# Moving prompt units by a phase and turning one phase's pages last in the attention stage of a YOCO step

## The chip, the cores and the metric

One core of one Trainium2 chip runs the whole program, in fp32 data with matmul operands split where more is needed. The metric is the device time of one execution in microseconds; lower is better. TensorE is PE, VectorE is DVE, ScalarE is ACT, GpSimd is POOL, and SyncE (SP) issues the large loads.

## The reference

The reference is one inference step of a decoder with two layers: a Conformer convolution layer, then a layer of stick-breaking attention, each followed by a gated ConvFFN. Only the attention matters here:

```python
z = jnp.einsum('bqhd,bkhd->bhqk', qb, kb) * scale + bias_f
causal = s_pos[None, :] < t_pos[:, None]
log_one_minus = jnp.where(causal, jax.nn.log_sigmoid(-z), 0.0)
after = lax.cumsum(log_one_minus, axis=3, reverse=True) - log_one_minus
w = jnp.where(causal, jnp.exp(jax.nn.log_sigmoid(z) + after), 0.0)
o = jnp.einsum('bhqk,bkhd->bqhd', w, vb)
```

It runs for one prompt of 1024 tokens (16 heads of 64) and for 8 sequences of 4 new tokens, each with 4096 cached keys and values in 32 pages of 128 rows, found by a page table. The kernel forms the weights as sigmoid(z) times the running product of sigmoid(-z) from the last key backwards.

## The kernel before, in words

The attention stage (`mix_pe`, `mix_act`, `mix_dve`, `mix_sp`, `mask_pool`) interleaves two jobs by hand, over 132 phases (`PHASES`):

- **Pages.** 256 pages of cached keys, two to a phase (`pages_turned`). PE turns a page of K by eight 128x128 transposes (`page_half_turned`, L2223: half 0 into one PSUM bank, half 1 into the next). ACT copies half 0 into `kt` (L2380), DVE half 1 (L2462). Four pages are a chunk; at every odd phase `page_scores` (L2236, 32-column tiles) scores one. ACT takes two sigmoids of it (`rests` L2386, `betas` L2391), DVE scans (L2473) and multiplies (L2482, `ws`), PE turns the weights (`page_weights_turned`, L2245), ACT copies them (L2397, `wT`), and `page_outputs` (L2259, 32-column tiles) multiplies by V, two pages a phase, four phases after they were turned.
- **Prompt units.** 96 units (`ATT`: pair of heads, query tile i, key block kc), each 128 to 512 keys wide. A unit scored in phase p (`prompt_scores`, L2274, tiles of 64 rows) gets its sigmoids on ACT (`rest` L2408, `beta` L2418, two heads each), scans on DVE (`rem` L2507) in the same phase, the product (`wq` L2519) in the next, is turned in phase p + 2 (`prompt_weights_turned`, L2284, copied by ACT, `wt` L2428) and multiplied by V at the end of that phase (`prompt_outputs`, L2293). Per pair of heads the 12 widths are 128, 256, 384 | 512, 128, 512 | 256, 512, 384 | 512, 512, 512; the bars part the four groups of three. Where a unit is the last of a pair of query tiles, DVE in phase p + 3 copies the accumulated outputs out and clears them (`prompt_finished`, L2527 and L2530), and PE waits for that in `outputs_free` before it adds any output to that bank. That is at units 1, 3, 7 and 11 of the twelve.

Phases come in fours. Before, a unit is scored in the phases with p % 4 of 0, 1 and 2. All turned blocks (page halves, prompt halves, chunks) take four PSUM banks in rotation; a turn may start when the bank that was filled four turns ago has been read (`bank_read`).

Each engine runs its own list in the order of the code, so the order in `mix_pe`, `mix_act` and `mix_dve` is what sets the work. For a phase PE does: turns, `prompt_scores`, the wait of `outputs_free`, `page_outputs`, `page_scores`, `prompt_outputs`. After the loop PE goes on with the output projection (`attention_product`, L1132), of which pieces lie in the last phases.

Of the kernel before, what the change touches and what calls it, by code (L numbers as in the profile page):

```python
# [63 lines left out]
def yoco_step(nc, ins, outs):  # L64
# [180 lines left out]
    with ExitStack() as ctx:  # L245
# [1807 lines left out]
        NU = len(ATT)  # L2053
# [5 lines left out]


        def unit_scored(p):
            if p >= 0 and p % 4 < 3 and 3 * (p // 4) + p % 4 < NU:
                return 3 * (p // 4) + p % 4
            return None

        def pages_turned(p):
            return (2 * p, 2 * p + 1) if 0 <= p < NPG // 2 else ()

        def chunk_scored(p):
            return p // 2 if p >= 0 and p % 2 == 1 and p // 2 < NCH else None  # L2070
# [1 line left out]

        turns, turn_order = {}, []
        for p in range(PHASES):
            pages, unit, chunk = pages_turned(p), unit_scored(p - 2), chunk_scored(p - 3)
            order = [("page", pages[0], 0)] if pages else []
            if unit is not None:
                order.append(("prompt", unit, 0))
            if pages:
                order.append(("page", pages[0], 1))  # L2080
            if chunk is not None:
                order.append(("pages", chunk))
            if pages:
                order += [("page", pages[1], 0), ("page", pages[1], 1)]
            if unit is not None:
                order.append(("prompt", unit, 1))
            for task in order:
                if task[0] != "page":
                    turns[task] = len(turns)
                turn_order.append(task)  # L2090
# [113 lines left out]
        def mix_pe(pe):  # L2204
# [104 lines left out]

            pe.wait_ge(s_wn, 1)  # L2310
            for p in range(PHASES):
                pages, turned, summed = pages_turned(p), unit_scored(p - 2), chunk_scored(p - 3)
                if pages:
                    page_half_turned(pages[0], 0)
                if turned is not None:
                    prompt_weights_turned(turned, 0)
                if pages:
                    page_half_turned(pages[0], 1)
                if summed is not None:
                    page_weights_turned(summed)  # L2320
                if pages:
                    page_half_turned(pages[1], 0)
                    page_half_turned(pages[1], 1)
                if turned is not None:
                    prompt_weights_turned(turned, 1)
                if p == 0:
                    outputs_opened()
                if p >= PHASES - 4 and p < PHASES - 1:
                    j = p - PHASES + 4
                    attention_product(pe, 0, 2 * j, 2 * j + 2)  # L2330
                if unit_scored(p) is not None:
                    prompt_scores(unit_scored(p))
                outputs_free(p)
                for x in pages_turned(p - 4):
                    page_outputs(x)
                if chunk_scored(p) is not None:
                    page_scores(chunk_scored(p))
                if turned is not None:
                    prompt_outputs(turned)

            attention_product(pe, 0, 6, KB)
            attention_product(pe, 1, 0, KB)
# [31 lines left out]
        def mix_act(act):  # L2374
            def page_copied(x):
                c, m = x // CP, x % CP
                act.wait_ge(s_th, 2 * x + 1)
                if c >= 1 and m == 0:
                    act.wait_ge(s_sc, c)
                nc.scalar.copy(kt[:, 0:4, m * P:(m + 1) * P], PS[:, turn_bank("page", x, 0), :].rearrange("p (a s) -> p a s", a=4)).then_inc(s_ka, 1)  # L2380

            def page_rests(c):
                act.wait_ge(s_sc, c + 1)
                if c >= 1:
                    act.wait_ge(s_r, c)
# [24 lines left out]

            def prompt_betas(u):
                pr, i, kc = ATT[u]
                w = keys_of(i, kc)
                for hh in range(2):
                    h = 2 * pr + hh
                    if u >= 1:
                        act.wait_ge(a_w, 2 * (u - 1) + hh + 1)
                    nc.scalar.activation(beta[hh][:, 0:w], PS[:, 4 + hh, 0:w], ACT.Sigmoid,  # L2418
                                         bias=sbias[:, h:h + 1]).then_inc(a_sg, 1)

            def prompt_weights_placed(u, hh):
                w = keys_of(*ATT[u][1:])
                act.wait_ge(t_full, turns["prompt", u, hh] + 1)
                if u == 0:
                    kbuf_stored(act)
                if u >= 1:
                    act.wait_ge(a_pv, u)
                nc.scalar.copy(wt[hh][:, 0:w], PS[:, turn_bank("prompt", u, hh), 0:w]).then_inc(t_read, 1)  # L2428

            q_done(act)  # L2430
            w_o_split(act)
            tok_all_stored(act)
            for p in range(PHASES):
                pages, turned, summed = pages_turned(p), unit_scored(p - 2), chunk_scored(p - 3)
                if pages:
                    page_copied(pages[0])
                if turned is not None:
                    prompt_weights_placed(turned, 0)
                if chunk_scored(p - 1) is not None:
                    page_betas(chunk_scored(p - 1))  # L2440
                if summed is not None:
                    page_weights_placed(summed)
                if pages:
                    page_copied(pages[1])
                if turned is not None:
                    prompt_weights_placed(turned, 1)
                if unit_scored(p) is not None:
                    prompt_rests(unit_scored(p))
                    prompt_betas(unit_scored(p))
                if chunk_scored(p) is not None:  # L2450
                    page_rests(chunk_scored(p))
                for k in ATT_BLOCKS.get(p, ()):
                    attention_high(act, k)


        def mix_dve(dve):
# [84 lines left out]
            for p in range(PHASES):  # L2541
                pages, scored, done = pages_turned(p), chunk_scored(p - 1), pages_turned(p - 5)
                if unit_scored(p - 3) is not None:
                    prompt_finished(unit_scored(p - 3))
                if done and done[1] % PAGES == PAGES - 1:
                    own_heads(done[1] // PAGES)
                if pages:
                    page_copied(pages[0])
                if scored is not None:
                    page_remainders(scored)  # L2550
                if pages:
                    page_copied(pages[1])
                if unit_scored(p - 1) is not None:
                    for hh in range(2):
                        prompt_weights(unit_scored(p - 1), hh)
                if scored is not None:
                    page_weights(scored)
                if unit_scored(p) is not None:
                    prompt_remainders(unit_scored(p))
                for k in ATT_BLOCKS.get(p, ()):  # L2560
                    attention_low_first(dve, k)
# [268 lines left out]
```

## Time and profile before

| | us |
|---|---|
| median of 3 runs (lowest, highest) | 3095.6 (3095.36, 3097.46) |
| the profiled execution's own time | 3093.14 |
| its span in the profile | 3091.2 |
| PE busy | 3053.9 (99%) |
| DVE busy | 1967.8 (64%) |
| ACT busy | 1374.9 (44%) |
| attention stage and the first two products behind it, 1466.2 to 2211.4 | 745.2 |

The page gives busy time by engine, the chain of work that ended last with its share by line, and the costliest groups. A number after L is a line of the kernel. In the chain of waits a piece is "start, length, what"; "issue" in it is time in which PE waited for something that no record names. In a timeline a number in brackets is the idle time just before the piece.

### The profile page before, as it was taken

How to read it: one execution, taken by the hardware profiler on the slowest of the kernel's cores; microseconds unless marked ns; L12 is line 12 of the kernel's file. 1: busy time of each engine (PE TensorE's matmuls, PEld its weight loads, DVE VectorE, ACT ScalarE, POOL GpSimd, SP SyncE). 2: the span in 40 equal slices, each digit the busy share in tenths (PEclk: the TensorE clock that was granted, in tenths of full speed). 3: DMA queues.
4: the chain of work that ended last, by engine and by line, in shares of the span. 5: the costliest groups of instructions: out<-in, count | busy, mean ns of one | idle time of the engine just before them, and what ended most of it. 6: DMA issues, size and time to landing. Idle time of an engine off the chain costs nothing.

```text
span 3091.2 us, 59913 instructions
## 1 busy us (share of the span) xinstructions
PE 3053.9 (99%) x23618; PEld 2591.5 (84%) x23618; DVE 1967.8 (64%) x2953; ACT 1374.9 (44%) x2349; POOL 211.5 (7%) x391
## 2 busy tenths in 40 slices
PE   8999999999999999999999999999999999999998
PEld 7987888888999998998666666666788888899998
DVE  6998677644655345533877877877567763565522
ACT  5445633233333333323767777777543233333322
POOL 0212000000000002221111110011000000000000
PEclk9999999999999999999999999999999999999999
DMA  4222233333333335647999999999623333333232
GB/s 130 80 77 82 82 89 95 96 106 113 107 93 89 96 104 182 193 145 226 358 390 383 382 382 385 389 394 371 231 86 92 96 94 111 110 110 89 84 109 86
DMA packets 482233, 534.47 MB, mean 173 GB/s; under 512 B 22129, under 2 KB 400362, under 8 KB 481752
## 3 DMA queue, kind: packets, MB, share of 16 engines
q1 hardware_dynamic: 467254, 482.90, 46.3%
q0 software_dynamic: 14608, 47.55, 4.6%
q8 instruction: 189, 3.10, 0.4%
q14 instruction: 90, 0.74, 0.1%
q10 hardware_dynamic: 92, 0.19, 0.0%
HBM read 486.84 MB, written 33.89 MB: 168 GB/s over the span
## 4 chain that ended last, share of the span: by engine, by line
PE 87%; DVE 8%; ACT 2%; issue 2%; DMA 1%; SPq 0%; DVEq 0%; POOL 0%; ACTq 0%; POOLq 0%
PE PS L1132 59%; PE PS L2223 8%; PE PS L2259 4%; PE PS L2236 4%; DVE mT L935 4%; PE PS L2274 3%; PE PS L2284 2%; PE PS L2293 2%; DVE wlo L363 1%; PE PS L2245 1%; PE PS L652 1%; ACT whi L358 1%; PE PS L1774 1%; PE PS L696 0%; PE PS L1005 0%
## 5 line engine op out<-in xcount | busy, mean ns | idle before, releaser
L363 DVE TENSOR_TENSOR wlo<-raw,whi 128x1024 fp32r<-128x1024 f32 (+1 forms) x368 | 442.0, 1201 | 572.4 <-ACT whi L358 559.4
L358 ACT CAST whi<-raw 128x1024 fp32r<-128x1024 f32 (+1 forms) x368 | 379.3, 1031 | 951.7 <-PE PS L1132 911.5
L1132 PE MATMUL PS<-xfh,whi 128*128 128x512 f32 (+2 forms) x2240 | 621.5, 328 | 0.8 <-DVE wlo L363 0.5
L1132 PE MATMUL PS<-xfh,wlo 128*128 128x512 f32 (+2 forms) x2240 | 618.9, 327 | 0.0
L1132 PE MATMUL PS<-xfl,whi 128*128 128x512 f32 (+2 forms) x2240 | 617.9, 327 | 0.0
L1132 PEld LDWEIGHTS PS<-xfh,whi 128*128 128x128 f32 x2240 | 378.9, 188 | 40.7 <-issue 3.6
L1132 PEld LDWEIGHTS PS<-xfl,whi 128*128 128x128 f32 x2240 | 379.3, 188 | 36.8 <-issue 0.5
L1132 PEld LDWEIGHTS PS<-xfh,wlo 128*128 128x128 f32 x2240 | 378.4, 188 | 36.3
L1132 PE MATMUL PS<-pA,whi 128*128 128x272 f32 (+1 forms) x1536 | 332.5, 324 | 0.0
L2223 PE MATMUL PS<-ident,kr 128*128 128x128 f32 x2048 | 276.7, 276 | 0.5 <-ACT kt L2380 0.5
L2223 PEld LDWEIGHTS PS<-ident,kr 128*128 128x128 f32 x2048 | 225.9, 140 | 46.8 <-issue 45.9
L1132 PEld LDWEIGHTS PS<-pA,whi 128*128 128x128 f32 x1536 | 241.2, 188 | 23.0 <-issue 0.5
L2462 DVE COPY kt<-PS 128x512 f32<-128x512 f32 x256 | 170.3, 678 | 99.9 <-PE PS L2223 99.5
L1132 PE MATMUL PS<-pA,wlo 128*128 128x272 f32 (+1 forms) x768 | 206.5, 323 | 0.0
L1580 DVE TENSOR_SCALAR cv<-gx,fT 128x512 f32<-128x512 f32 (+1 forms) x132 | 49.4, 403 | 197.9 <-issue 191.4
L2380 ACT COPY kt<-PS 128x512 f32<-128x512 f32 x256 | 152.3, 596 | 48.4 <-PE PS L2223 45.5
L1584 DVE SCALAR_TENSOR_TENSOR cv<-gx,fT,cv 128x512 f32<-128x512 f32 (+1 forms) x264 | 142.5, 581 | 3.1
L935 DVE SCALAR_TENSOR_TENSOR mT<-u,vec,mT 128x513 f32<-128x513 f32 (+1 forms) x203 | 135.9, 745 | 4.3 <-ACT mT L842 4.3
L1522 ACT ACTIVATE gel<-cv 128x512 f32<-128x512 f32 (+1 forms) x88 | 56.8, 646 | 183.8 <-DVEq L1591 183.8
L1132 PEld LDWEIGHTS PS<-pA,wlo 128*128 128x128 f32 x768 | 127.9, 188 | 11.7
L2259 PE MATMUL PS<-vr,wT 128*32 128x256 f32 x2048 | 136.8, 385 | 0.3
L2236 PE MATMUL PS<-kt,qst 128*32 128x512 f32 x1024 | 122.2, 594 | 5.5 <-issue 4.0
(355 smaller groups left out, 4926.2 us busy)
## 6 DMA issues: line engine op xcount, KB each, us to landing
kr<-in_cache_k SPq DMA_DIRECT2D x256, 512.0 KB, 6.5
vr<-in_cache_v SPq DMA_DIRECT2D x256, 512.0 KB, 6.3
raw<-in_ffn_w_gate SPq DMA_DIRECT2D x88, 512.0 KB, 3.7
raw<-in_ffn_w_up SPq DMA_DIRECT2D x88, 512.0 KB, 3.7
raw<-in_ffn_w_down SPq DMA_DIRECT2D x64, 512.0 KB, 3.9
raw<-in_ffn_w_down SPq DMA_DIRECT2D x32, 384.0 KB, 3.3
raw<-in_conv_w_glu SPq DMA_DIRECT2D x16, 512.0 KB, 4.1
raw<-in_conv_w_out SPq DMA_DIRECT2D x16, 512.0 KB, 4.0
```

The source lines that it names most:

```text
L358: nc.scalar.copy(whi[b][:, 0:blocks_of(t), :], raw[t % RAWS][:, 0:blocks_of(t), :]).then_inc(w_hi, 1)
L363: nc.vector.tensor_tensor(wlo[t % RAWS][:, 0:n, :], raw[t % RAWS][:, 0:n, :], whi[b][:, 0:n, :].bitcast(F32), ALU.subtract).then_inc(w_lo, 1)
L935: glu_then(nc.vector.scalar_tensor_tensor(out=d, in0=src, scalar=w, in1=d, op0=ALU.mult, op1=ALU.add))
L1132: mm = nc.tensor.matmul(PS[:, s + c, 0:c1 - c0], stationary(wt, t, kw + k), x(k0 + k)[:, c0:c1], start=start and k == 0 and wt is whi and ...
L1584: then(nc.vector.scalar_tensor_tensor(out=d, in0=win(j), scalar=tap, in1=s_, op0=ALU.mult, op1=ALU.add))
L2223: mm = nc.tensor.transpose(PS[:, bank, j * P:(j + 1) * P], kr[slot][:, a * P:(a + 1) * P], ident[:])
L2236: mm = nc.tensor.matmul(PS[32 * g:32 * g + 32, 2, :], qst[:, c // SEQ_CHUNKS, a, :], kt[:, a, :], start=e == 0, stop=e == 1, skip_group_ch ...
L2259: mm = nc.tensor.matmul(PS[32 * g:32 * g + 32, 3, 0:256], wT[c % 2][:, m, 32 * g:32 * g + 32], vr[slot][:, 256 * g:256 * g + 256], start=F ...
L2274: mm = nc.tensor.matmul(PS[:, 4 + hh, 0:w], qp[pr % 2][r, i * P:(i + 1) * P], kp[pr % 2][r, 512 * kc:512 * kc + w], start=True, stop=True)
L2284: mm = nc.tensor.transpose(PS[:, bank, j * P:(j + 1) * P], wq[hh][:, j * P:(j + 1) * P], ident[:])
L2380: nc.scalar.copy(kt[:, 0:4, m * P:(m + 1) * P], PS[:, turn_bank("page", x, 0), :].rearrange("p (a s) -> p a s", a=4)).then_inc(s_ka, 1)
L2462: nc.vector.tensor_copy(kt[:, 4:8, m * P:(m + 1) * P], PS[:, turn_bank("page", x, 1), :].rearrange("p (a s) -> p a s", a=4)).then_inc(s_kd, 1)
```

## The change

Prompt units are scored in the phases with p % 4 of 1, 2 and 3 instead of 0, 1 and 2. In the phases with p % 4 == 2 from 6 to 126 (31 of them, `turns_last`) PE runs first the page outputs, then the prompt scores, then the two pages' turns; such a phase has no prompt unit and no chunk to turn. A chunk scored at p % 4 == 3 is turned two phases later instead of three. ACT and DVE lists follow: in such a phase ACT does `page_betas`, `prompt_rests`, both page copies, then `prompt_betas`; DVE copies both page halves after `page_weights`. Two of the last phases carry three blocks of the projection each, in place of three phases with two. `own_heads` gets a wait for the prompt outputs.

```diff
         def unit_scored(p):
-            if p >= 0 and p % 4 < 3 and 3 * (p // 4) + p % 4 < NU:
-                return 3 * (p // 4) + p % 4
+            if p >= 0 and p % 4 > 0 and 3 * (p // 4) + p % 4 - 1 < NU:
+                return 3 * (p // 4) + p % 4 - 1
             return None
+
+        def turns_last(p):
+            return p % 4 == 2 and 4 <= p < NPG // 2
+
+        def chunk_turned(p):
+            return chunk_scored(p - 3) if p % 4 == 0 else chunk_scored(p - 2) if p % 4 == 1 else None
...
-                if p >= PHASES - 4 and p < PHASES - 1:
-                    j = p - PHASES + 4
-                    attention_product(pe, 0, 2 * j, 2 * j + 2)
...
+                if p in (PHASES - 3, PHASES - 2):
+                    j = p - PHASES + 3
+                    attention_product(pe, 0, 3 * j, 3 * j + 3)
+                if turns_last(p):
+                    outputs_free(p)
+                    for x in pages_turned(p - 4):
+                        page_outputs(x)
+                    if unit_scored(p) is not None:
+                        prompt_scores(unit_scored(p))
+                    for x in pages:
+                        page_half_turned(x, 0)
+                        page_half_turned(x, 1)
...
+                if turns_last(p):
+                    if chunk_scored(p - 1) is not None:
+                        page_betas(chunk_scored(p - 1))
+                    if unit_scored(p) is not None:
+                        prompt_rests(unit_scored(p))
+                    for x in pages:
+                        page_copied(x)
+                    if unit_scored(p) is not None:
+                        prompt_betas(unit_scored(p))
+                    continue
...
                 if done and done[1] % PAGES == PAGES - 1:
+                    if unit_scored(p - 3) is not None:
+                        dve.wait_ge(a_pv, unit_scored(p - 3) + 1)
                     own_heads(done[1] // PAGES)
-                if pages:
+                if pages and not turns_last(p):
                     page_copied(pages[0])
...
                 if scored is not None:
                     page_weights(scored)
+                if turns_last(p):
+                    for x in pages:
+                        page_copied(x)
```

On PE, before, from the end of a phase with p % 4 == 1 into the next (the pages in `kr_165` and `kr_166` are those of p = 6; L2223 turns a page, L2284 and L2245 turn weights, L2274 is a prompt score, L2259 page outputs, L2236 a chunk's scores, L2293 prompt outputs):

```order
L2274 MATMUL PS<-kp_160,qp_161 128x256 x2
L2259 MATMUL PS<-vr_173,wT_140 32x256 x4
L2259 MATMUL PS<-vr_174,wT_140 32x256 x4
L2236 MATMUL PS<-kt,qst 32x512 x8
L2223 MATMUL PS<-ident,kr_165 128x128 x4
L2284 MATMUL PS<-ident,wq_182 128x128
L2223 MATMUL PS<-ident,kr_165 128x128 x4
L2245 MATMUL PS<-ident,ws 128x128 x4
L2223 MATMUL PS<-ident,kr_166 128x128 x8
L2284 MATMUL PS<-ident,wq_183 128x128
L2274 MATMUL PS<-kp_160,qp_161 128x384 x2
```

The same place now (L2229 turns a page, L2290 weights, L2280 is a prompt score, L2265 page outputs, L2242 a chunk's scores):

```order
L2265 MATMUL PS<-vr_163,wT_141 32x256 x4
L2265 MATMUL PS<-vr_164,wT_141 32x256 x4
L2280 MATMUL PS<-kp_160,qp_161 128x256 x2
L2229 MATMUL PS<-ident,kr_165 128x128 x8
L2229 MATMUL PS<-ident,kr_166 128x128 x8
L2229 MATMUL PS<-ident,kr_167 128x128 x4
L2290 MATMUL PS<-ident,wq_182 128x128
L2229 MATMUL PS<-ident,kr_167 128x128 x4
L2229 MATMUL PS<-ident,kr_168 128x128 x8
L2290 MATMUL PS<-ident,wq_183 128x128
L2280 MATMUL PS<-kp_160,qp_161 128x384 x2
L2265 MATMUL PS<-vr_171,wT_141 32x256 x4
```

The page outputs stand right behind the prompt outputs of the phase before, and ten turned blocks now follow one prompt score without a break.

On ACT, now, the same two phases, for a unit of 256 keys (L2403 and L2408 are a chunk's sigmoids, L2425 and L2435 a unit's, L2397 copies a turned page half, L2445 a turned prompt half):

```order
L2403 ACTIVATE rests<-PS,nb 128x512
L2408 ACTIVATE betas<-PS,pb 128x512
L2425 ACTIVATE rest_178<-PS,nsb 128x256
L2425 ACTIVATE rest_179<-PS,nsb 128x256
L2397 COPY kt<-PS 128x4x128 x2
L2435 ACTIVATE beta_180<-PS,sbias 128x256
L2435 ACTIVATE beta_181<-PS,sbias 128x256
L2397 COPY kt<-PS 128x4x128
L2445 COPY wt_184<-PS 128x128
L2397 COPY kt<-PS 128x4x128
```

Before, the two page copies came ahead of the unit's sigmoids; now the next phase's first page copy stands behind all four of them.

## Rows read from the trace of the kernel before

**Rows 1.** The page: busy us and share, and the chain that ended last.

```profile
PE 3053.9 (99%) x23618; PEld 2591.5 (84%) x23618; DVE 1967.8 (64%) x2953; ACT 1374.9 (44%) x2349; POOL 211.5 (7%) x391
...
PE 87%; DVE 8%; ACT 2%; issue 2%; DMA 1%; SPq 0%; DVEq 0%; POOL 0%; ACTq 0%; POOLq 0%
```

**Rows 2.** Windows: stretch, length, busy us of PE, PEld, DVE, ACT, POOL; clock, DMA.

```profile
1466.20:2211.40 745.20, 738.16 (x8738) 503.34 (x8738) 585.25 (x895) 527.84 (x1033) 73.90 (x128) 1.00 0.98 372
1753.59:1845.08 91.49, 90.91 (x1089) 62.05 (x1088) 72.47 (x112) 65.36 (x128) 9.35 (x16) 1.00 1.01 386
```

**Rows 3.** Chain of waits, 1817 to 1836: start us, length us, what.

```profile
1820.02 0.59 PE PS L2223 x4
1820.61 0.44 PE PS L2284 x4
...
1829.59 0.42 PE PS L2274 x4
1830.01 1.00 PE PS L2259 x16
1831.01 0.87 PE PS L2293 x32
1831.88 1.90 PE PS L2223 x16
1833.78 0.63 PE PS L2274 x4
...
1835.41 1.72 PE PS L2236 x16
```

**Rows 4.** The same view at the stage's start: transposes behind a prompt score.

```profile
1466.34 0.42 PE PS L2274 x4
1466.76 1.90 PE PS L2223 x16
```

**Rows 5.** The same view at the stage's end: page outputs twice in a row.

```profile
2202.48 1.86 PE PS L2259 x32
```

**Rows 6.** The same view: where PE waits in one round of 16 phases.

```profile
1776.04 0.04 issue
1776.08 1.07 PE PS L2259 x16
1777.15 0.15 issue
1777.30 1.92 PE PS L2236 x16
...
1799.65 0.06 issue
1799.71 1.92 PE PS L2236 x16
...
1845.08 0.26 issue
1845.34 1.92 PE PS L2236 x16
```

**Rows 7.** Timeline of ACT: start, length, operation; brackets: idle before it.

```profile
1719.72 1.27 ACT L2408 ACTIVATE rest<-PS,nsb 128x512 f32<-128x512 f32 x2 [0.92 <-PE PS L2274]
1720.88 1.27 ACT L2418 ACTIVATE beta<-PS,sbias 128x512 f32<-128x512 f32 x2
1722.46 0.69 ACT L2386 ACTIVATE rests<-PS,nb 128x512 f32<-128x512 f32 x1 [0.31 <-PE PS L2236]
1723.05 0.58 ACT L2380 COPY kt<-PS 128x512 f32<-128x512 f32 x1
1723.52 0.60 ACT L2428 COPY wt<-PS 128x512 f32<-128x512 f32 x1
```

**Rows 8.** Timeline of DVE, the same columns.

```profile
1711.07 0.42 DVE L2527 COPY aT<-PS 128x256 f32<-128x256 f32 x1 [2.02 <-PE PS L2293]
1711.62 0.27 DVE L2530 MEMSET PS<- 128x256 f32 x1
...
1720.59 2.45 DVE L2507 TENSOR_TENSOR_SCAN rem<-rest,rem,later 128x512 f32<-128x512 f32 x2
1723.89 0.69 DVE L2462 COPY kt<-PS 128x512 f32<-128x512 f32 x1 [0.85 <-PE PS L2223]
...
1724.68 1.28 DVE L2473 TENSOR_TENSOR_SCAN rems<-rests,rems,zero 128x512 f32<-128x512 f32 x1
...
1726.46 1.28 DVE L2519 TENSOR_TENSOR wq<-beta,rem 128x512 f32<-128x512 f32 x2
1727.66 0.69 DVE L2482 TENSOR_TENSOR ws<-betas,rems 128x512 f32<-128x512 f32 x1
```

**Rows 9.** Timeline of PE at the stage's start: two waits.

```profile
1477.18 0.66 PE L2223 MATMUL PS<-ident,kr 128*128 128x128 f32 x4 [0.25 <-ACT kt L2380]
...
1479.65 1.92 PE L2236 MATMUL PS<-kt,qst 128*32 128x512 f32 x16 [1.60 <-issue]
```

**Rows 10.** Loads of one round: GB/s in 40 slices, and issues with us to landing.

```profile
GB/s 415 404 389 338 407 404 408 408 413 401 413 408 413 410 399 413 406 411 403 413 404 411 397 310 331 369 397 411 312 281 340 394 413 356 306 303 401 420 406 394
...
kr<-in_cache_k SPq DMA_DIRECT2D x32, 512.0 KB, 6.9
vr<-in_cache_v SPq DMA_DIRECT2D x32, 512.0 KB, 6.8
```

More of the change, by code:

```diff
@@ L2074, in yoco_step @@
         for p in range(PHASES):
-            pages, unit, chunk = pages_turned(p), unit_scored(p - 2), chunk_scored(p - 3)
+            pages, unit, chunk = pages_turned(p), unit_scored(p - 2), chunk_turned(p)
             order = [("page", pages[0], 0)] if pages else []
@@ L2311, in mix_pe @@
             for p in range(PHASES):
-                pages, turned, summed = pages_turned(p), unit_scored(p - 2), chunk_scored(p - 3)
-                if pages:
[L2314 to L2323, printed above, removed]
@@ L2324, in mix_pe @@
-                if turned is not None:
-                    prompt_weights_turned(turned, 1)
+                pages, turned, summed = pages_turned(p), unit_scored(p - 2), chunk_turned(p)
+                if not turns_last(p):
+                    if pages:
+                        page_half_turned(pages[0], 0)
+                    if turned is not None:
+                        prompt_weights_turned(turned, 0)
+                    if pages:
+                        page_half_turned(pages[0], 1)
+                    if summed is not None:
+                        page_weights_turned(summed)
+                    if pages:
+                        page_half_turned(pages[1], 0)
+                        page_half_turned(pages[1], 1)
+                    if turned is not None:
+                        prompt_weights_turned(turned, 1)
@@ L2326, in mix_pe @@
                 if p == 0:
                     outputs_opened()
-                if p >= PHASES - 4 and p < PHASES - 1:
-                    j = p - PHASES + 4
-                    attention_product(pe, 0, 2 * j, 2 * j + 2)
[L2331 to L2337, printed above, removed]
@@ L2338, in mix_pe @@
-                if turned is not None:
-                    prompt_outputs(turned)
+                if p in (PHASES - 3, PHASES - 2):
[10 more added lines that the diff above has]
+                        page_half_turned(x, 1)
+                else:
+                    if unit_scored(p) is not None:
+                        prompt_scores(unit_scored(p))
+                    outputs_free(p)
+                    for x in pages_turned(p - 4):
+                        page_outputs(x)
+                    if chunk_scored(p) is not None:
+                        page_scores(chunk_scored(p))
+                    if turned is not None:
+                        prompt_outputs(turned)
@@ L2433, in mix_act @@
             for p in range(PHASES):
-                pages, turned, summed = pages_turned(p), unit_scored(p - 2), chunk_scored(p - 3)
+                pages, turned, summed = pages_turned(p), unit_scored(p - 2), chunk_turned(p)
+                if turns_last(p):
[5 more added lines that the diff above has]
+                        page_copied(x)
+                    if unit_scored(p) is not None:
+                        prompt_betas(unit_scored(p))
+                    continue
                 if pages:
@@ L2545, in mix_dve @@
                 if done and done[1] % PAGES == PAGES - 1:
+                    if unit_scored(p - 3) is not None:
+                        dve.wait_ge(a_pv, unit_scored(p - 3) + 1)
                     own_heads(done[1] // PAGES)
-                if pages:
+                if pages and not turns_last(p):
                     page_copied(pages[0])
@@ L2550, in mix_dve @@
                     page_remainders(scored)
-                if pages:
+                if pages and not turns_last(p):
                     page_copied(pages[1])
```

## The prediction

> **What bounds the kernel now.** I read the page first, for the share of PE: it is busy 99% of the span and holds 87% of the chain that ended last [rows 1]. Then the windows of the attention stage, where all edits lie: 745 us long, PE busy for 738 of them at granted clock 1.00, the full 2.4 GHz, DVE for 585, ACT for 528 [rows 2]. So PE is the bound of the stage, DVE is next, and a gain must come out of PE's own list. The chain in a round of 16 phases (91.49 us) shows that PE hardly waits [rows 2, 6]; what it loses beyond work is at the changes of tile shape, read from the chain [rows 3 to 5].
>
> **The price of a change of shape.** PE has three kinds of work: turns (128x128), prompt scores (64 rows) and outputs and chunk scores (32 columns). One block of turns, four 128x128 transposes into a bank, takes 0.44 inside a run, but 0.59 behind outputs: 0.15 for coming to turns [rows 3]. Behind a prompt score sixteen transposes take 1.90, against 4 x 0.4375 = 1.75: again 0.15 [rows 4]. Page outputs take 1.00 behind another kind, and two sets in a row 1.86, so the second takes 0.86: 0.14 for coming to outputs [rows 3, 5]. Prompt scores of 128 keys take 0.42, of 256 keys 0.63, which is 0.21 for each 128 and 0.21 for coming to them [rows 3]. The price hangs on the kind that comes, so I take 0.21 for scores behind outputs, which no row shows.
>
> The Trainium skill says in "TensorE: Matmul & The Clock Gate", Step-by-step, that TensorE pulls weight loads ahead of matmuls in flight when row groups don't conflict or the load goes to the background buffer. Held against every load, that would make a change of shape free and the term below zero; the trace has 0.14 to 0.21 at each, and the sum goes by the trace.
>
> **What the new order saves on PE.** Per four phases the old order has 11 changes of shape, the new one 9. Out go two comings to turns, one to outputs and one to scores (0.30 + 0.14 + 0.21 = 0.65); in come outputs to scores and scores to turns (0.21 + 0.15 = 0.36). The gain is 0.29 in each of the 31 phases that turn last: **-9.0 us**. The amount of other PE work is the same: as many turns, scores, outputs and products.
>
> **Waits of before that go.** In one round PE waits at page scores three times, 0.15, 0.06 and 0.26 us, and each time the scores then take 1.92 in the chain instead of 1.72 [rows 3, 6]: 1.07 us. Page outputs once wait 0.04 and take 1.07 for 1.00: 0.11. All lie in phases with p % 4 = 3, where DVE comes late to its page copies, behind the last unit's scans (two scans of 512 keys are 2.45 [rows 8]). In that phase PE now also has a prompt score of 0.6 to 1.06 before the scores, and I find at least 0.3 us of room in each group. 1.18 x 8 rounds is **-9.4 us**; the bounds are 0, if DVE stays late, and that. At the start of the stage PE waits 1.60 for the first such scores and 0.25 for a copy [rows 9]. The unit scanned before them is now 256 keys wide instead of 384, and 0.84 of scores lie between. I take **-1.4 us**, between 0 and -2.8.
>
> **New waits.** A block that had to wait takes 0.66 where a block in a run takes 0.44 [rows 3, 9], and PE started 0.05 after the ACT copy that it waited for had ended; so each wait costs 0.22 of refill on top of its lateness. Page outputs: 1.07 for 0.85, the same 0.22.
>
> *(a) The outputs' bank.* In a phase that turns last, page outputs follow the prompt outputs of the phase before at once. If those ended a pair of query tiles, PE must first wait until DVE has copied and cleared the bank. DVE starts 0.05 after PE's end, copies 0.42 and has cleared at 0.82 after its start [rows 8], so PE goes on about 0.92 later, and loses 1.14. Before, turns and a prompt score covered this. The unit in question is the third of its group, and only unit 11 of twelve ends a pair there: p = 18, 34, ... 114, 7 times: **+8.0 us**.
>
> *(b) The ACT copy behind `prompt_betas`.* From the end of the prompt scores (time 0) with 512 keys: ACT starts at 0.04, two sigmoids take 1.16, two page copies 0.96, two sigmoids 1.16, so the next phase's first copy starts at 3.32, ends at 3.91, and PE may go on at 3.95 [rows 7], by the spacing of starts. PE meanwhile has eight blocks, 0.15 + 8 x 0.4375 = 3.65, before the ninth wants that bank (the ten blocks run through four banks). Late by 0.30, cost 0.52 in the group 512, 512, 512. In the group 256, 512, 384 one of the eight blocks is half as wide, so PE is there at 3.43: cost 0.74. With a second unit of 128 or 256 keys ACT is in time. Eight each: (0.52 + 0.74) x 8 = **+10.1 us**.
>
> *(c) The DVE copy behind `page_weights`.* In the group 512, 128, 512, from the end of the prompt outputs of the phase before (time 0): the chunk's scan starts at 0.10 and holds DVE for 1.19, the two products of a 512-key unit for 1.20, the chunk's product for 0.59, the copy takes 0.69: 3.77, released at 3.82 [rows 8]. PE: outputs 0.86, scores 0.42, 0.15 and five blocks of 0.4375, there at 3.62. Cost 0.20 + 0.22 = 0.42, x 8 = **+3.4 us**. With wider second scores there is no wait.
>
> *(d) The chunk turned a phase sooner.* After the group 512, 128, 512 the blocks and outputs of width 128 are short: PE reaches the chunk's turn 2.57 + 1.00 + 0.22 + 0.59 + 0.44 + 0.44 = 5.26 after the start of the phase. DVE must have copied the page half (end of its turn 1.14, DVE from 1.18, 0.60), scanned the chunk (1.19), copied the other half (0.60), made two 512-key products (1.19) and the chunk's (0.69): 5.45, released at 5.49 [rows 8]. Cost 0.45, x 8 = **+3.6 us**. Elsewhere there is 0.1 to 0.8 of room.
>
> **What costs nothing, and what hides it.** `own_heads` waits for prompt outputs that end 0.9 later than page outputs; the next phase's turns, over 3 us, cover it. The product pieces of the last phases are the same blocks in two lots, between the same kinds of work; if a low part came late there, at most 1 us. K and V loads: SP issues them in order, each page freed three phases ahead of its use. The closest is now a K page freed in a phase 0 and turned at the end of the phase 2 run, some 12 us later, against 6.9 to landing [rows 10]. The round moves 386 GB/s and its best slice 420 [rows 2, 10]: room for 6% or more, more than any gain here would ask. If pages came late it would show as waits for DMA in turns.
>
> **Sum.** -9.0 - 9.4 - 1.4 + 8.0 + 10.1 + 3.4 + 3.6 = **+5.3 us**. On the profiled execution of 3093.1 that is 3098.4; the median of the runs is 3095.6, 2.5 above, so 3100.9. About 0.2% (6.2 us) is what a measurement of this kernel can tell from no change: 3089.4 to 3101.8. The forecast lies inside it, near its slow end.
>
> **Rivals.**
>
> *Slower: DVE's lateness stays.* The mechanism is the page scores of p % 4 = 3. DVE is busy for 72.5 of 91.5 us of a round [rows 2], and its copies now stand behind a scan of 2.45 for the second unit. Should they end 0.3 later than I reckon, the three waits a round come back and -9.4 is lost: 3110.3. For it: my room of 0.3 is thin. Against: PE itself is late there by (b), which gives DVE time.
>
> *Faster: only the bank wait is real.* If the short lateness of (b), (c) and (d), 0.2 to 0.5 each, is eaten up because PE arrives later than a run without any pause would, 17.1 goes and the sum is -11.8: 3083.8. With half of it, 3092. For it: each of these margins is below a single copy of 0.6. Against: (b) is counted from PE's own scores and can't be moved by earlier delays.
>
> *The clock.* The first transposes at the head of the program aside, no row of this stage is below 1.00 [rows 2]. The longest run of turns grows from 3.2 to 4.5 us (7 and 10 blocks). If the clock dropped to the lower level for each such run, 31 x 4.4 us more on top of the forecast would give about 3237. The Trainium skill's "TensorE: Matmul & The Clock Gate", Part 4, says that transposes don't count as a busy PE in the same way; by that rule such a run is idle time to the gate. The stage turns blocks in every phase already and holds 1.00, so I give it 0.02.
>
> **How the numbers follow.** Forecast and its near neighbours (all four waits there within a third of their size, 3093 to 3106): 0.52. DVE's lateness stays: 0.25. Waits mostly absent: 0.18. Clock 0.02, something else 0.03. The range reaches to both rivals' main parts, 3086 to 3112. Faster by over 0.2% takes most of the third case: 0.18. Slower by over 0.2% takes the second case and a third of the first: 0.42. Within: 0.40.
>
> **What would show it.** Right: 9 changes of shape in four phases; page outputs idle some 0.9 behind prompt outputs 7 times, released by DVE's clearing; a transpose of the next phase's second page waiting for an ACT copy 16 times; a wait for the DVE product before a chunk's turn 8 times; no idle before page scores except at the start. Wrong: more than 0.3 us idle before page scores in most phases with p % 4 = 3, turns waiting for DMA, scores behind outputs at another price than 0.21, or a total of PE idle in the stage far from 20 us.

## The result, and the profile after

| | before | changed |
|---|---|---|
| median us (lowest, highest), 7 runs each | 3096.83 (3093.57, 3099.83) | 3106.64 (3103.03, 3108.62) |
| profiled execution, us | 3093.14 | 3106.78 |
| its span, us | 3091.2 | 3104.8 |

The ratio is 1.0033, with a 95% interval of 1.0024 to 1.0043: the change costs 9.8 us, where +5.3 was forecast. That is slower by more than 0.2%, inside the range, and beyond the 6.2 us up to which "no change" was said to reach. The two profiled spans differ by 13.6 us, more than the medians, because the profiled execution of before lay 3.7 below its median. Inside the attention stage the two traces are 11.0 us apart, from one instruction of PE near its start (1465.21 before, 1466.34 now) to one just behind its end (2211.34, 2223.50); the account further down goes by that.

The page of the changed kernel, busy times and chain, to be read against [rows 1]:

```profile
PE 3055.6 (98%) x23618; PEld 2594.6 (84%) x23618; DVE 1972.9 (64%) x2953; ACT 1375.2 (44%) x2349; POOL 212.3 (7%) x391
...
PE 80%; DVE 9%; ACT 4%; DMA 3%; issue 2%; SPq 1%; DVEq 0%; POOL 0%; ACTq 0%; POOLq 0%
```

PE's busy time has grown by 1.7 us only, but its share of the chain fell from 87% to 80%. DVE has 9% of it for 8, ACT 4% for 2, DMA 3% for 1: PE now hands the chain to others. The windows of one round of 16 phases, against the second of [rows 2]:

```profile
1750.74:1843.72 92.98, 90.85 (x1088) 62.13 (x1088) 73.19 (x112) 65.38 (x128) 9.31 (x16) 1.00 1.00 382
```

It is 92.98 us for 91.49 before, with the same busy time of PE, 90.85 against 90.91. The granted clock is the same 1.00. PE's waits, the changed kernel (line, whom it waited for: us in total, times, longest):

```profile
PE PS L2265 <- DVE PS L2557: 6.6, 7, 0.9
...
PE PS L2265 <- DMA vr<-in_cache_v: 2.8, 6, 0.7
PE PS L2229 <- ACT kt L2397: 2.5, 8, 0.3
...
PE PS L2290 <- DVE kt L2489: 1.0, 3, 0.4
...
PE PS L2265 <- ACT wT L2414: 0.9, 1, 0.9
PE PS L2242 <- issue: 0.8, 2, 0.4
```

Of the waits listed in [rows 6] none is left: the 0.8 at page scores (L2242) are two waits at the stage's start. New are seven for DVE's clearing, six for a page of V, eight for ACT's page copy and three for DVE's copy. PE's list hides short waits. That of its weight loads (PEld) has 24 for ACT's page copy where PE's has eight; they stand in three of the four groups of a round:

```profile
PEld PS L2229 <- ACT kt L2397: 8.8, 24, 0.6
```

The same round in PE's timeline, whose brackets give the idle time and its end:

```profile
1750.78 1.07 PE L2265 MATMUL PS<-vr,wT 128*32 128x256 f32 x16 [0.95 <-DVE PS L2557]
...
1773.59 0.64 PE L2265 MATMUL PS<-vr,wT 128*32 128x256 f32 x8 [0.58 <-DMA vr<-in_cache_v]
...
1801.39 0.66 PE L2229 MATMUL PS<-ident,kr 128*128 128x128 f32 x4 [0.32 <-ACT kt L2397]
```

The chain of the same round shows the prices of shapes, and the chunk's turn that waits for DVE's product:

```profile
1748.96 0.92 PE PS L2299 x32
...
1750.78 1.07 PE PS L2265 x16
1751.85 0.63 PE PS L2280 x4
1752.48 2.33 PE PS L2229 x20
...
1754.92 1.56 PE PS L2229 x12
...
1774.22 0.42 PE PS L2280 x4
...
1788.65 0.61 DVE ws L2509
...
1789.31 0.66 PE PS L2251 x4
```

Prompt scores of 256 keys behind outputs take 0.63 and of 128 keys 0.42, so coming to them costs 0.21 behind outputs too; five blocks behind scores take 2.33 = 5 x 0.4375 + 0.14. With L2299 ending at 1749.88 and page outputs ending at 1751.85, 0.86 of work took 1.97: the wait for clearing costs 1.11. The three blocks at 1754.92 take 1.56 where three blocks in a run take 1.31, so 0.25 is lost there too: the third of them had to wait for ACT's page copy.

The comparison that carries the rest is made from the starts of the page scores, of which there is one every two phases. The table gives, for the round that begins at p = 63, the time from the scores of one phase with p % 4 = 3 to those four phases later, by group of units (widths), worked out from the timelines, and the length of a steady round from start to start of the scores:

| | 128, 256, 384 | 512, 128, 512 | 256, 512, 384 | 512, 512, 512 | steady round |
|---|---|---|---|---|---|
| before | 21.73 | 23.44 | 22.42 | 23.90 | 91.49 |
| changed | 23.50 | 22.57 | 22.89 | 23.81 | 92.77 to 93.14 |
| experiment 1 | 22.81 | 23.24 | 23.10 | 24.11 | 93.27 |
| experiment 2 | 22.38 | 22.80 | 22.62 | 23.87 | 91.67 |
| experiment 3 | 22.81 | 22.57 | 22.89 | 23.81 | 92.08 |
| experiment 4 | 23.37 | 22.57 | 22.79 | 23.59 | 92.33 to 93.10 |
| experiment 5 | 22.41 | 22.52 | 22.32 | 23.63 | 90.88 |
| experiment 6 | 22.38 | 22.80 | 22.62 | 23.82 | 91.62 |
| experiment 7 | 23.50 | 22.57 | 22.89 | 23.81 | 92.77 |
| experiment 8 | 23.33 | 22.57 | 22.66 | 23.40 | 91.96 to 92.98 |
| experiment 9 | 22.39 | 22.57 | 22.65 | 23.41 | 91.01 |
| experiment 10 | 22.38 | 22.52 | 22.33 | 23.40 | 90.63 |

With before the groups can't be set side by side, because there the units stand a phase sooner; among the others they can. Against experiment 2, which moves the units alone, the changed kernel loses 1.12 in the first group and 0.27 in the third, and gains 0.23 and 0.06 in the others. (The changed kernel's round in the table has a wait of 0.26 for a page of V; it costs nothing beyond the wait for DVE's copy, since experiment 7, which has the copy's wait alone, has the same 22.57.)

### The profile page after: what moved, and what is told of

It is laid out like the page before. It is cut to its first block, busy times and chain, and to the rows that moved or that the text cites. A ratio compares the mean times of both kernels' runs of the same rounds, so it can differ in the third digit from the quotient of the medians.

```text
span 3104.8 us, 59913 instructions
## 1 busy us (share of the span) xinstructions
PE 3055.6 (98%) x23618; PEld 2594.6 (84%) x23618; DVE 1972.9 (64%) x2953; ACT 1375.2 (44%) x2349; POOL 212.3 (7%) x391
## 4 chain that ended last, share of the span: by engine, by line
PE 80%; DVE 9%; ACT 4%; DMA 3%; issue 2%; SPq 1%; DVEq 0%; POOL 0%; ACTq 0%; POOLq 0%
PE PS L1132 59%; PE PS L2229 5%; DVE mT L935 4%; PE PS L2265 3%; PE PS L2242 3%; PE PS L2280 2%; PE PS L2299 2%; PE PS L2290 2%; DMA vr<-in_cache_v 1%; DVE wlo L363 1%; PE PS L652 1%; ACT whi L358 1%; ACT kt L2397 1%; SPq L2169 1%; PE PS L2251 1%
## 5 line engine op out<-in xcount | busy, mean ns | idle before, releaser
L2229 PE MATMUL PS<-ident,kr 128*128 128x128 f32 x2048 | 278.0, 276 | 4.1 <-ACT kt L2397 2.5
L2229 PEld LDWEIGHTS PS<-ident,kr 128*128 128x128 f32 x2048 | 225.9, 140 | 43.0 <-issue 32.0
L2397 ACT COPY kt<-PS 128x512 f32<-128x512 f32 x256 | 151.5, 599 | 76.3 <-PE PS L2229 73.4
L2265 PE MATMUL PS<-vr,wT 128*32 128x256 f32 x2048 | 138.1, 384 | 10.3 <-DVE PS L2557 6.6
L2425 ACT ACTIVATE rest<-PS,nsb 128x128 f32<-128x128 f32 (+3 forms) x192 | 101.0, 578 | 74.2 <-PE PS L2280 73.8
```

The source lines that it names most:

```text
L2229: mm = nc.tensor.transpose(PS[:, bank, j * P:(j + 1) * P], kr[slot][:, a * P:(a + 1) * P], ident[:])
L2265: mm = nc.tensor.matmul(PS[32 * g:32 * g + 32, 3, 0:256], wT[c % 2][:, m, 32 * g:32 * g + 32], vr[slot][:, 256 * g:256 * g + 256], start=F ...
```

## The experiments

Each ran beside the kernel before on one chip, but experiments 1 to 4, 5 to 7 and 8 to 10 on three different ones; so versions are compared by their ratios to the kernel before, given with 95% intervals, and by their rounds. Theory at the start: PE's waits add up as priced from the rows, and each goes with its cause.

**1. No phase turned last.**

```diff
-            return p % 4 == 2 and 4 <= p < NPG // 2
+            return False
```

> The changed kernel, but no phase turns its pages last; units stay moved by a phase and the chunk of p % 4 = 3 is still turned a phase sooner. Theory (the rows of the changed kernel add up): the shape saving of 9.0 us goes, and with it the waits for DVE's clearing (7 x 1.1), for the ACT copy (8 x 1.4) and for a V page (8 x 0.6), 24 us together; the chunk's early turn keeps 8 x 0.43 and the last phases their 0.9. Against before: -9.4 (waits at page scores gone) -1.4 +3.4 +0.9 = 6 to 7 us faster, so about 16 us below the changed kernel. Rival (moving the units costs by itself, because DVE comes late to its copies): within 2 us of before, with page scores still waiting in phases with p % 4 = 3.

Measured: 1.0043 (1.0029 to 1.0056), 13.3 us above before. That is some 3 above the changed kernel, which the intervals don't tell apart from it. The theory is wrong by 20 us, and the rival's "within 2 us of before" is wrong too. The steady round is 93.27. Its page scores don't wait. ACT, DVE and PE in the phase with 128 keys (timelines):

```profile
1773.57 0.69 DVE L2489 COPY kt<-PS 128x512 f32<-128x512 f32 x1 [1.11 <-PE PS L2229]
...
1774.87 0.63 ACT L2425 ACTIVATE rest<-PS,nsb 128x128 f32<-128x128 f32 x2
...
1775.56 0.67 DVE L2489 COPY kt<-PS 128x512 f32<-128x512 f32 x1
...
1776.14 1.28 DVE L2546 TENSOR_TENSOR wq<-beta,rem 128x512 f32<-128x512 f32 x2
...
1776.88 0.66 PE L2290 MATMUL PS<-ident,wq 128*128 128x128 f32 x4 [0.46 <-DVE wq L2546]
```

A phase 2 without a unit to turn and without a chunk to turn is PE's shortest (four blocks, one score, outputs), and it is where DVE has most to do: a scan, two copies, two products of 512 keys. The next phase's first prompt block then waits 0.46 for its product. Sixteen waits of about 0.3 for an ACT page copy stand in the other groups.

**2. The units' move alone.**

```diff
-            return p % 4 == 2 and 4 <= p < NPG // 2
+            return False
...
-            return chunk_scored(p - 3) if p % 4 == 0 else chunk_scored(p - 2) if p % 4 == 1 else None
+            return chunk_scored(p - 3)
```

> Only the prompt units are moved by a phase: no phase turns its pages last, and every chunk is turned three phases after it was scored, as before. Theory: the same as with no phase turned last, less the 8 waits of 0.43 before the early chunk's turn: 9 to 10 us faster than before. Rival (the early turn costs nothing, what stands there is a wait that would come a block later anyway): equal within 1 us to the kernel with no phase turned last.

Measured: 1.0005 (0.9996 to 1.0014), no change; round 91.67. Not 10 us faster, and not near experiment 1. The waits of before are gone, but this stands in their place, in the chain at p % 4 = 2 and 3 of the group 256, 512, 384:

```profile
1792.34 1.08 PE PS L2280 x4
...
1793.45 1.27 ACT rest L2425 x2
...
1795.17 0.70 ACT beta L2435
1795.87 0.48 ACT kt L2397
...
1796.40 0.66 PE PS L2229 x4
```

The end of the scores (1793.42), two sigmoids, two more, a page copy, PE goes on: 2.98. With the refill the wait costs 0.53. In the group of three 512 the same costs 0.42. So the larger part of the wait that the prediction called (b) belongs to the units' move, and is there without any phase turned last. Another 0.5 of a round stands in the group 512, 128, 512, where PE waits for DVE's product and then for ACT's copy:

```profile
1771.76 0.66 PE PS L2290 x4
1772.42 1.47 PE PS L2229 x12
```

These would take 0.44 and 1.31 in a run. Together that is the 1.4 that the waits of before were worth, and a little more.

Experiments 1 and 2 differ in the early turn of the chunk alone, and that is 1.6 us of a round, although its own wait (d) is 0.3. In phases 0 and 1 of each group the steps between page scores grow by 0.44, one block: 12.30 for 11.86, 11.76 for 11.32, 11.69 for 10.92 (where (d) adds 0.33), 12.31 for 11.84. In phases 2 and 3 they should fall by 0.44, and fall by 0.01, 0.00, 0.29 and 0.23. The block is taken out of phases in which PE then waits for DVE and ACT.

**3. The bank's wait taken out.** The seven phases behind a finished pair of tiles keep the old order.

```diff
-            return p % 4 == 2 and 4 <= p < NPG // 2
+            return p % 4 == 2 and 4 <= p < NPG // 2 and p % 16 != 2
```

> The changed kernel, but the 7 phases p = 18, 34, ... 114, in which page outputs wait for DVE's clearing of the bank, keep the old order. Theory: each gives back 1.11 of wait and loses 0.29 of shape saving: 5.7 us below the changed kernel. Rival (the pause lets DVE, ACT and the page loads catch up, and is lost again at the V page or at the next late copy): 0 to 2 us below it, with longer waits for vr.

Measured: 1.0013 (1.0004 to 1.0022), 0.0020 below the changed kernel's ratio, 6 us, where the theory has 5.7. In part that is luck. The steady round is 92.08 for 92.77, so the seven phases give back 0.69 each and not 0.82, because with the old order PE waits longer for ACT's page copy in the same group; the rest comes from the V page, which is no longer waited for. What comes in its place is (c), DVE's page copy, one each round:

```profile
1772.96 0.63 PE L2290 MATMUL PS<-ident,wq 128*128 128x128 f32 x4 [0.39 <-DVE kt L2489]
```

**4. ACT's order: both betas later.**

```diff
                     for x in pages:
                         page_copied(x)
-                    if unit_scored(p) is not None:
-                        prompt_betas(unit_scored(p))
                     continue
...
                     prompt_weights_placed(turned, 0)
+                if turns_last(p - 1):
+                    prompt_betas(unit_scored(p - 1))
```

> The changed kernel, but in a phase that turns last ACT leaves the unit's two betas until after the next phase's first page copy and first prompt copy. Theory: the ninth block no longer waits for the copy behind the betas (0.76 and 0.65 in two of four groups); the betas now end about 4.4 after the prompt scores, so that the next prompt scores wait up to 0.5 in the group 256, 512, 384 and hardly in 512, 512, 512: 5 to 8 us below the changed kernel. Rival (the wait only moves to the next prompt scores or to DVE's products): 0 to 3 us below it.

Measured: 1.0016 (1.0007 to 1.0025), 5 us below the changed kernel, at the low end. The ACT copy is waited for no more; the next prompt scores wait for the betas as foreseen:

```profile
1799.50 0.92 PE L2280 MATMUL PS<-kp,qp 64*128 64x384 f32 x4 [0.37 <-ACT beta L2435]
```

After these four my first account had to change: the units' move doesn't save, it exchanges page-score waits for waits for ACT's copy and DVE's product, and the chunk's early turn costs. Experiments 5 and 6 test that, and 7 the V page.

**5. One beta later, on top of the units' move.** Only the second head's beta moves, behind the next phase's first page copy and first prompt copy.

```diff
-            def prompt_betas(u):
+            def prompt_betas(u, heads=(0, 1)):
...
-                for hh in range(2):
+                for hh in heads:
...
                     prompt_weights_placed(turned, 0)
+                if p % 4 == 3 and unit_scored(p - 1) is not None:
+                    prompt_betas(unit_scored(p - 1), (1,))
...
-                    prompt_betas(unit_scored(p))
+                    prompt_betas(unit_scored(p), (0,) if p % 4 == 2 else (0, 1))
```

> Units moved by a phase alone (no phase turned last, chunks turned as before), and on ACT the second head's beta of a unit scored in p % 4 = 2 is left until after the next phase's first page copy and first prompt copy. Theory (in the round of the units-only kernel the wait for the copy behind the betas costs 0.53 and 0.42 in two groups, and nothing else of size is left): the ninth block no longer waits, the next prompt scores wait at most 0.3 in one group; a round of 91.67 falls to 90.9 to 91.2, 4 to 6 us below the units-only kernel and 3 to 5 below before. Rival (DVE is the limit there, ACT's order doesn't matter): round within 0.1 of 91.67, with waits for DVE's products instead.

Measured: 0.9974 (0.9964 to 0.9985), 3089.21 us, 7.2 below before; round 90.88. Faster than both kernels, and by more than the 3 to 5 us expected; the rounds, 0.6 shorter than before, account for some 5 of the 7. Against experiment 2 three groups gain 0.24 to 0.30 each, also the group 512, 128, 512. The chain where experiment 2 waited, in the group of three 512, is PE's alone:

```profile
1814.83 1.06 PE PS L2280 x4
1815.88 1.00 PE PS L2265 x16
1816.89 0.59 PE PS L2229 x4
1817.47 0.44 PE PS L2290 x4
1817.91 1.31 PE PS L2229 x12
```

The round isn't free of waits, though. In the group 256, 512, 384 page scores still take what they take after a wait, where they take 1.72 in a run:

```profile
1798.06 1.92 PE PS L2242 x16
```

With such short waits in the other groups some 0.8 of the round is left. The expectation of experiment 9 calls 90.88 wait-free; it isn't.

**6. Turned last in one group only.**

```diff
-            return p % 4 == 2 and 4 <= p < NPG // 2
+            return p % 16 == 14 and p < NPG // 2
...
+            if turns_last(p):
+                return None
+            if turns_last(p + 1):
+                return chunk_scored(p - 2)
+            return chunk_scored(p - 3)
```

> The units-only kernel, with pages turned last only in the 8 phases p = 14, 30, ... 126 (group 512, 512, 512), and the chunk turned a phase sooner only ahead of those. Theory: there the shape saving is 0.29, the wait for the ACT copy grows from 0.42 to 0.65, no other wait comes: round 91.6, 0 to 1 us below the units-only kernel. Rival 1 (the early chunk turn costs by itself, as the 1.6 us of a round between the kernel with no phase last and the units-only kernel suggest): round 92.0 or more. Rival 2 (the shape saving is not there): round 91.9.

Measured: 1.0001 (0.9992 to 1.0010); round 91.62 for 91.67. The theory's 91.6, and neither rival's. With the late turns in place the chunk's early turn costs nothing in this group; for the others this run doesn't show it.

**7. The pair's loads later.**

```diff
-                if x % 32 == 12 and x // 32 + 1 < PAIRS:
+                if x % 32 == 20 and x // 32 + 1 < PAIRS:
```

> The changed kernel, with the loads of the next pair's K, Q and V (1.5 MB) put four phases later in SP's list (x % 32 = 20 instead of 12). Theory (the wait for a V page, 0.46 to 0.78 of a round, comes from these loads behind the burst that follows the late turns): it goes, and the wait for DVE's page copy in the group 512, 128, 512, about 0.6, takes its place, since PE arrives there sooner: 0 to 2 us below the changed kernel. Rival (the page loads are late because K pages are freed late, whatever the pair's loads do): V pages still waited for, at another place, no change.

Measured: 1.0027 (1.0018 to 1.0036), 2 us below the changed kernel's ratio, no more than the intervals allow; but the trace decides. The V page is not waited for, all steady rounds are 92.77, and DVE's copy is waited for, 0.39 and its refill:

```profile
1775.02 0.63 PE L2290 MATMUL PS<-ident,wq 128*128 128x128 f32 x4 [0.39 <-DVE kt L2489]
```

**8. The split betas in the changed kernel** (the edit of experiment 5, in the list for phases turned last too).

> The changed kernel with ACT's second beta of a unit scored in p % 4 = 2 left until after the next phase's first page copy and first prompt copy (the first beta stays where it was). Theory: the wait for the copy behind the betas (0.76 and 0.65 of a round) goes but for 0.3 at the ninth block, the next prompt scores wait about 0.5 in the group 256, 512, 384: a round of about 92.2 to 92.4 for 92.9, 4 to 5 us below the changed kernel, still above before. Rival (once ACT is in time, DVE's products are next and late by as much): round 92.8.

Measured: 1.0009 (1.0000 to 1.0018); rounds of 91.96 to 92.33, and one of 92.98. 7 us below the changed kernel's ratio, somewhat more than expected, and still not below before. The first group falls from 23.50 to 23.33: the short wait for ACT's copy in it is mostly gone too.

**9. The same, without the phases behind finished tiles** (`turns_last` with `p % 16 != 2`, `chunk_turned` as in experiment 6).

> The same, with pages turned last only in the three groups whose page outputs don't wait for DVE's clearing, and the chunk turned sooner only ahead of those phases. Theory (per group against the wait-free round of 90.88: -0.29 each for shapes, +0.6 for DVE's copy in the group 512, 128, 512, +0.43 for the early chunk and +0.5 for the prompt scores in 256, 512, 384, +0.1 in 512, 512, 512): round 91.5 to 91.7, 5 to 7 us above the kernel with the split betas alone. Rival (the shape saving wins where ACT is in time): round 90.6 or less, below the kernel with the split betas alone.

Measured: 0.9989 (0.9980 to 0.9998); round 91.01. Between theory and rival: 0.13 above the round of experiment 5, where 0.6 to 0.8 was expected. Against experiment 5 the three groups differ by +0.05, +0.33 and -0.22; with the shape saving of 0.29 in each, their waits cost 0.34, 0.62 and 0.07 more than there. I had put them at 0.6, 0.93 and 0.1, as if experiment 5 had none.

**10. Split betas, turned last in the group of three 512 alone.**

> Split betas, and pages turned last only in the 8 phases of the group 512, 512, 512. Theory: shapes -0.29, waits +0 to +0.2: round 90.6 to 90.8, 0 to 2 us below the kernel with the split betas alone. Rival (the phase is bound by DVE or ACT, and no saving of PE shows): round 90.9 or more.

Measured: 0.9975 (0.9966 to 0.9985), 3088.07 us; round 90.63 for 90.88. The 0.25 of a round is the shape saving of one phase, 0.29, nearly whole. The time can't be told from that of experiment 5 (ratio 0.9974), the round can. It is the version with the shortest round, 8.2 us below before.

## Why the prediction was right or wrong

The range held, and the forecast's sign and kind were right: the saving is given back in waits. 9.8 came for 5.3, or 11.0 by the trace of the stage. That it came so near is in part luck, since what was left out of the sum went both ways.

**The prices of shapes: right.** 0.15, 0.14 and 0.21 stand in the trace after, also 0.21 for scores behind outputs, which no row had shown. Experiment 10 shows the 0.29 as 0.25 of a round. The Trainium skill's rule on weight loads pulled ahead ("TensorE: Matmul & The Clock Gate", Step-by-step) doesn't hide a change of tile shape here: 0.14 to 0.21 us of each stands in PE's chain. The Trainium skill says in "TensorEngine Tiling (Array Packing)", Key Properties, that a change of tiling mode drains the engine, and a price at each change agrees with that; no run here shows that it is the drain which takes the time.

**The waits of before: gone, but not a gain.** The step "-9.4 us" failed as an entry. PE's page-score waits did go (0.8 us in two places is left). The entry was even too small, for the rows of before missed one wait in each round, at a prompt turn that takes 0.52 for 0.33 in a run (with 0.07 just before it):

```profile
1758.95 0.52 PE PS L2284 x3
```

So 1.4 of a round went, not 1.18. But experiment 2, with nothing but the units' move, is no faster than before: the same move puts the ACT copy behind a unit's betas on the path, 0.53 and 0.42 of a round, and DVE's product with a further copy, 0.5. I had booked the whole of (b) to the turning last, and so could not see that the move alone comes out even. At the stage's start, where 1.4 was booked, PE waited 1.7 in all for 2.4 before, as a new wait of 0.85 for DVE's product came: about half of it.

**(a) The outputs' bank: right.** 7 waits, 0.95 idle each, 1.11 with refill, for 1.14 foreseen. Experiment 3 gives 0.69 of the 0.82 back that this leaves beside the shape saving. Behind (b) it is the largest cost.

**(b) The ACT copy: its time right, its owner wrong.** In the chain after, in the group 256, 512, 384:

```profile
1796.36 1.08 PE PS L2280 x4
...
1798.05 0.68 ACT rest L2425
1798.73 0.96 ACT kt L2397 x2
...
1800.14 0.72 ACT beta L2435
1800.86 0.48 ACT kt L2397
...
1801.39 0.66 PE PS L2229 x4
```

From the scores' end (1797.44) to PE's start it is 3.95, as worked out. Cost there 0.76 for 0.74, in the last group 0.65 for 0.52, since the prompt block behind it waits too. That is 0.15 x 8 = 1.2 us more than in the sum. And "with a second unit of 128 or 256 keys ACT is in time" was wrong for 256 keys: in the group 128, 256, 384 the copy comes just late in the 7 phases that turn last, 0.25 each by the chain, 1.8 us.

**(c) DVE's copy: right as a wait, 0.61 for 0.42, and mostly hidden.** It shows in two rounds, and in experiments 3 and 7 in all (0.39 idle and 0.22 of refill); why the copy comes 0.2 later than worked out stays open. In six rounds between, something that I had ruled out came first: **a page of V was late**, six times, up to 0.70 idle. The step that failed is "the closest is now a K page". SP's list in that stretch:

```profile
1749.22 0.34 SPq L2169 DMA_DIRECT2D vr<-in_cache_v  x1
1753.68 0.34 SPq L2169 DMA_DIRECT2D kr<-in_cache_k  x1
...
1759.57 0.44 SPq L2195 DMA_DIRECT2D kp<-k_feature_major  x1
...
1760.80 1.53 SPq L2197 DMA_DIRECT2D vp<-out  x1
...
1765.51 0.60 SPq L2169 DMA_DIRECT2D vr<-in_cache_v  x1
```

K pages are freed only when they are turned, now at the phase's end, so SP issues nothing from 1749.56 to 1753.68, and in the 5.5 us behind that the loads move only 227 GB/s (DMA share 0.77). With 1753.68 come six pages in a row and the next pair's K, Q and V, and the V page of 1765.51 lands at 1773.54, 8.03 later. I had followed the order of the page loads, but left the pair's 1.5 MB out of the queue. It takes both: experiment 3, where SP has no pause of more than 2.2 us at that place, and experiment 7, with the pair's loads elsewhere, each have no wait for V. Where the page is late by 0.25 to 0.39 the round stays 92.77, that of (c) alone; where by 0.58 to 0.70 it grows to between 92.98 and 93.14. So V costs 0.37 + 0.26 + 0.21 = 0.8 us beyond (c), and (c) 8 x 0.61 = 4.9: 5.7 us where 3.4 stood.

**(d) The early chunk: its own wait there, but smaller (0.34 for 0.45), the effect around it not seen.** The block ahead of the chunk's turn ends at 1789.19 and the turn starts at 1789.31, so 0.12 of waiting and 0.22 of refill; the steps between page scores have 0.33. That is 0.9 us less than in the sum. Experiments 1 and 2 show 1.6 us of a round for it where no phase turns last. In the changed kernel turning last takes part of that back: the round of experiment 1 is 93.27, of the changed kernel 92.77 to 93.14.

**The last phases: missed.** "At most 1 us" was the bound, and nearly all of it came. With the last unit scored at p = 127 ACT comes late to the chunk's weights; PE waits 0.86 for them:

```profile
2203.81 0.43 ACT betas L2408
...
2204.39 0.59 ACT wT L2414
...
2205.03 1.07 PE PS L2265 x16
```

Against the sum, then, for the 5.7 us that the stage's trace has beyond 5.3: V page with (c) +2.3, (b) +1.2, ACT's copy in the first group +1.8, last phases +0.9, the stage's start +0.7; and the other way (d) -0.9, (a) -0.2 and the wait of before that the rows missed -2.0. These add up to 3.8. The other 1.9 is not assigned; by the medians, which have 4.5 beyond 5.3, it would be 0.7.

**The rivals.** DVE's lateness at page scores did not stay, although the time came near that rival's side. "Only the bank's wait is real" is refuted by the others: (b) and (d) come eight times each, (c) or a page of V in all eight rounds. The clock held: in the run of ten blocks the granted clock was 1.00, the level of 2.4 GHz (windows, columns as in [rows 2], the granted clock third from the end).

```profile
1797.40:1802.05 4.65, 4.30 (x38) 3.82 (x36) 3.99 (x5) 4.58 (x9) 0.00 (x0) 1.00 1.03 410
```

So ten blocks of transposes, with PE busy for 4.30 of 4.65 us, didn't lower the clock here. The Trainium skill's remark in "TensorE: Matmul & The Clock Gate", Part 4, that transposes don't count as a busy PE in the same way would have made it fall by the rival's reading, and that reading is refuted; how the chip counts them no run shows.

## What to carry to other kernels

In a hand-ordered pipeline where one engine is at 99%, price a move by the wait it ends and by the one it starts in the same step: moving a unit by a phase changed which neighbour was late, not whether PE waited. Look for the cheap reorder on the engine that is waited for (here one activation of up to 0.58 us, moved behind two copies, took the units' move from no change to 7 us faster) before reordering the full engine. Look for short waits too: three of at most 0.12 us idle, which no list of PE's waits showed, cost 0.25 to 0.34 with the refill, some 2 us each over the stage. A reorder that holds back a buffer's release delays every load behind it in that queue, also those that it was never meant to touch.

## What the runs showed of the hardware

TensorE's cost for a change of tile shape depends on the kind that comes, not on the one that goes: 0.14 to 0.15 for 128x128 and 128x32, 0.21 for 64x128, from either neighbour. A PE instruction group that had to wait costs about 0.2 us more than its idle time (page outputs 1.07 in the chain for 0.86, a block 0.66 for 0.44), so a recorded wait of 0.95 was worth 1.11. This refill doesn't add to the price of a change of shape: page outputs that wait and also change the shape take the same 1.07, for 1.00 without the wait [rows 3, 6]. A gap of 4 us in SP's issues let the loads fall to 227 GB/s for 5.5 us, and with 1.5 MB of other loads behind it PE felt it 20 us later, although the round as a whole moved 382 GB/s at a DMA share of 1.00.
